# Two score pairs in flight, sums two steps behind, and finer norm and head units in a fused encoder layer

### Which function is being tuned?

```python
x = post_norm(x, swiglu_half(x, ffn1_w_gu, ffn1_w_down), ln1_g, ln1_b)   # D_MODEL 1024, D_FF 2816
z = x @ w_in                                                             # q | k | v | gu | gv
s = einsum('bqhmd,bkhmd->bhmqk', q, k) * HEAD_DIM ** -0.5                # 4 heads, 2 maps each, head dim 64
s = s - slopes * dist                                                    # ALiBi; then the chunk-causal mask
p = softmax(s)
a = einsum('bhqk,bkhe->bqhe', p[:, :, 0] - lam * p[:, :, 1], v)          # then RMS norm per head
g = gelu(gu) * (tril(W_s) @ layer_norm(gelu(gv)) + b)                    # chunks of 128 positions
x = post_norm(x, concat(a, g) @ w_out, ln2_g, ln2_b)
x = post_norm(x, cross_attention(x, mem_k, mem_v, wq, wo), ln3_g, ln3_b) # 256 memory rows, 4 heads
x = post_norm(x, swiglu_half(x, ffn2_w_gu, ffn2_w_down), ln4_g, ln4_b)
```

### What was edited?

All prompt tiles (`FAST = ORDER`) use a new attention step. Its unit issues first the sums of step i-2 and then the scores of step i, and scores take one of two pairs of banks, 3 and 4 or 0 and 1, whichever is free first. Banks 0 and 1 are two of the three that the feed-forward uses. The exponential can therefore run a whole step before its sums are issued. The gating, head-transpose and cross-attention scores take any of the banks 3, 4, 0 and 1 instead of fixed ones. Each layer norm's apply unit is split in two (`lng`, `lnb`), and the head unit `af` in two (`af`, `as`), so that other VectorE work can stand between the halves. In the cost model a unit that has no matmul is ready only when its first engine is free, the exponential starts after its own matmuls, and the feed-forward stream stands back before a residual load (`xf`) until the buffers of that load are free. The second tile's input is loaded earlier (from feed-forward unit 12 instead of from the first down-projection). The arithmetic of each element is unchanged.

```diff
+FAST = ORDER
...
 
+def behind(t):
+    return 2 if t in FAST else 1
+
...
-FOLLOW = ({0: "af", 1: "ag", 3: "afT"}, {0: "af", 2: "ag", 4: "afT"})
+FOLLOW = ({0: ("af", "as"), 1: ("ag",), 3: ("afT",)}, {0: ("af",), 1: ("as",), 2: ("ag",), 4: ("afT",)},
+          {1: ("af", "as"), 2: ("ag",), 3: ("afT",)}, {1: ("af",), 2: ("as",), 3: ("ag",), 5: ("afT",)})
 
...
-            units.append(("lnb", gi, t, b))
+            units += [("lng", gi, t, b), ("lnb", gi, t, b)]
...
-        late = FOLLOW[t % NQ > 0].get(J)
-        if h > 0 and late:
-            units.append((late, t, h - 1))
-    units += [("at", t, len(steps)), ("af", t, 3), ("ag", t, 3), ("afT", t, 3)]
+        if h > 0:
+            units += [(late, t, h - 1) for late in FOLLOW[(t % NQ > 0) + 2 * (t in FAST)].get(J, ())]
+    units += [("at", t, len(steps) + j) for j in range(behind(t))]
+    units += [("af", t, 3), ("as", t, 3), ("ag", t, 3), ("afT", t, 3)]
...
+    if u == ("xf", 1):
+        return Work([("gb", SMP, 0), ("xr", 1, SMP, 3, 0), ("xn", 0, SMP, 0)])
+    if k == "xf" and u[1] > 1:
+        return Work([("lnb", 3, u[1] - 2, b) for b in range(4)])
...
         _, gi, t = u
         last = {0: ("bns", 1, t, pairs(t) - 1), 3: ("bns", 2, t, pairs(t) - 1), 1: ("bns", "wout", t, pairs(t) - 1), 2: ("bns", "wo", t, pairs(t) - 1)}[gi]
         return Work([last], 0.0, [("DVE", 0.2 * blocks(t) + 0.2, None), ("POOL", POW, ("lnr", gi, t))])
+    if k == "lng":
+        _, gi, t, b = u
+        return Work([("lnr", gi, t)] + ([("gainS", gi)] if t == SMP and gi > 0 else []), 0.0, [("DVE", 1.3, u)])
     if k == "lnb":
         _, gi, t, b = u
-        return Work([("lnr", gi, t)] + ([("gainS", gi)] if t == SMP and gi > 0 else []), 0.0, [("DVE", 2.6, u)])
+        return Work([("lng", gi, t, b)], 0.0, [("DVE", 1.3, u)])
     if k == "lnx":
         _, gi, t, b = u
         return Work([("lnb", gi, t, b)], 0.0, [("ACT", 1.1, u)])
...
+        return Work([("gb", t, b)] + [("uT", t, g) for g in range(4)], 8 * TR + 0.1, [("DVE", DVE5, u)], [("F", None, u) if t in FAST else ("M", 4, u)])
     if k == "at":
         Q, steps, i = t % NQ, attn_steps(t), u[2]
-        deps, pe, ops, takes = [], 0.0, [], []
+        j, deps, pe, sums, ops, takes = i - behind(t), [], 0.0, 0.0, [], []
+        if j >= 0:
+            h, J = steps[j]
+            sums = 2 * (4 - max(J - 4 * Q, 0)) * MM1
+            deps += [("vS", t, h // 2), ("E", t, j)]
+            if J >= 4 * Q:
+                deps.append(("P", t, j))
+            if J == 0:
+                takes += [("M", 5 + b, ("ao", t, h)) for b in range(3)]
+            if J == 4 * Q + 3:
+                ops.append(("PE", 0.0, ("O", t, h)))
         if i < len(steps):
             h, J = steps[i]
             n = 4 - max(J - 4 * Q, 0)
-            deps += [("qT", t, h), ("kT", t, h // 2)] + ([("E", t, i - 1)] if i else [])
-            pe += 0.25
-            takes += [("M", 3, ("E", t, i)), ("M", 4, ("E", t, i))]
+            deps += [("qT", t, h), ("kT", t, h // 2)]
+            pe = 0.25
+            takes += [("P", None, ("E", t, i))] if t in FAST else [("M", 3, ("E", t, i)), ("M", 4, ("E", t, i))]
             pieces = (2 if n > 2 else 1) if h == 0 else 1
             extra = 1 if J >= 4 * Q else 0
-            ops.append(("ACT", 0.2 * (pieces + extra) + 0.215 * n, ("E", t, i)))
+            ops.append(("ACT", 0.2 * (pieces + extra) + 0.215 * n, ("E", t, i), pe + (sums if t in FAST else 0.0)))
             if extra:
                 ops.append(("DVE", 0.4, ("P", t, i)))
-        if i > 0:
-            h, J = steps[i - 1]
-            n = 4 - max(J - 4 * Q, 0)
...
-        return Work(deps, pe, ops, takes)
+        return Work(deps, pe + sums, ops, takes)
     if k == "af":
-        return Work([("O", t, u[2])], 0.0, [("DVE", 3.6, ("ao", t, u[2])), ("DVE", 2.2, None), ("POOL", POW, u)])
+        return Work([("O", t, u[2])], 0.0, [("DVE", 3.6, ("ao", t, u[2]))])
+    if k == "as":
+        return Work([("ao", t, u[2])], 0.0, [("DVE", 2.2, None), ("POOL", POW, u)])
     if k == "ag":
-        return Work([("af", t, u[2])], 0.0, [("DVE", 1.4, u)])
+        return Work([("as", t, u[2])], 0.0, [("DVE", 1.4, u)])
     if k == "afT":
-        return Work([("ag", t, u[2])], 4 * TR, [("ACT", ACT5, u)], [("M", 3, u)])
+        return Work([("ag", t, u[2])], 4 * TR, [("ACT", ACT5, u)], [("F", None, u) if t in FAST else ("M", 3, u)])
     if k == "out":
...
-            takes += [("M", 3, ("ce", t, i)), ("M", 4, ("ce", t, i))]
-            ops.append(("ACT", 2 * ACT5, ("ce", t, i)))
+            takes += [("F", None, ("ce", t, i))] * 2 if t in FAST else [("M", 3, ("ce", t, i)), ("M", 4, ("ce", t, i))]
+            ops.append(("ACT", 2 * ACT5, ("ce", t, i), pe))
...
-            if bank is None:
-                ids = [i for i in ((0, 1, 2, 5, 6, 7) if pool == "D" and self.spare else (0, 1, 2) if pool == "D" else (3, 4, 5, 6, 7)) if i not in [o[0] for o in out]]
+            if pool == "P":
+                bank = min((3, 0), key=lambda i: (max([self.now] + [self.at(self.bank[n]) for n in (i, i + 1) if n in self.bank]), self.taken.get(i, 0)))
+                out.append((bank, freed))
+                bank += 1
+            elif bank is None:
+                ids = [i for i in ((0, 1, 2, 5, 6, 7) if pool == "D" and self.spare else (0, 1, 2) if pool == "D" else (3, 4, 0, 1) if pool == "F" else (3, 4, 5, 6, 7)) if i not in [o[0] for o in out]]
...
             t = max(t, self.chunk(self.count + i, key) + LANDS)
+        if work.ops and not work.pe:
+            t = max(t, self.free.get(work.ops[0][0], 0.0))
...
-        for engine, took, ev in work.ops:
+        for engine, took, ev, *into in work.ops:
+            if into:
+                t = start + into[0] + HOP
...
-        psD = [st.enter_context(nc.psum_tensor("psd%d" % i, [128, 512], F32)) for i in range(3)]
+        psA = st.enter_context(nc.psum_tensor("psa", [128, 2, 512], F32))
+        psD = [psA[:, 0, :], psA[:, 1, :], st.enter_context(nc.psum_tensor("psd", [128, 512], F32))]
         psS = st.enter_context(nc.psum_tensor("pss", [128, 2, 512], F32))
         psO = [st.enter_context(nc.psum_tensor("pso%d" % i, [128, 512], F32)) for i in range(3)]
         PS = psD + [psS[:, 0, :], psS[:, 1, :]] + psO
+        PAIR = {0: psA, 3: psS}
...
+
+            def fixed(t, bank):
+                return None if t in FAST else bank
...
             def attention(t, i):
-                Q = t % NQ
-                steps = attn_steps(t)
-                nJ = 4 * Q + 4
+                if t in FAST:
+                    sums(t, i - 2)
+                    scores(t, i)
+                else:
+                    scores(t, i)
+                    sums(t, i - 1)
+
+            def scores(t, i):
+                Q, steps = t % NQ, attn_steps(t)
                 if i < len(steps):
                     h, J = steps[i]
                     c0 = max(J - 4 * Q, 0) * 128
-                    pss = [take(("S", t, i, m), [("E", t, i)], bank=3 + m) for m in range(2)]
+                    pss = [take(("S", t, i, m), [("E", t, i)], bank=fixed(t, 3 + m)) for m in range(2)]
                     pe.wait_ge("qT", t, h)
                     if J >= 4 * Q:
                         pe.wait_ge("kT", t, h)
                         op = e.matmul(pss[m][:, c0:TT], lhsT=kT[m * 64:(m + 1) * 64, h, J * 128:(J + 1) * 128], rhs=mr[m * 64:(m + 1) * 64, Q0 + h, c0:TT],
                                       start=True, stop=True)
                     op.then_inc(*M.inc("S", ("S", t, i)))
-                if i == 0:
+
+            def sums(t, i):
+                if i < 0:
                     return
-                h, J = steps[i - 1]
+                Q = t % NQ
+                h, J = attn_steps(t)[i]
                 lo = max(J - 4 * Q, 0)
                 if J == 0:
                     for k in range(3):
                         o_bank[k] = take(("O", t, h, k), [("ao", t, h)], bank=5 + k)
                 if J >= 4 * Q:
                     pe.wait_ge("vS", t, h // 2, lo // 2)
-                pe.wait_ge("E", t, i - 1)
+                pe.wait_ge("E", t, i)
                 if J >= 4 * Q:
-                    pe.wait_ge("diag", t, i - 1)
+                    pe.wait_ge("diag", t, i)
                 for m in range(2):
                     for qb in range(lo, 4):
                         k, c = (m * 4 + qb) // 3, (m * 4 + qb) % 3 * 129
                         op = e.matmul(o_bank[k][:, c:c + 129], lhsT=Pt[m][J % 2][:, qb * 128:(qb + 1) * 128], rhs=vS[:, J, h, :],
                                       start=J == 0 and c == 0, stop=J == 4 * Q + qb, skip_group_check=True)
-                if J == nJ - 1:
+                if J == 4 * Q + 3:
                     op.then_inc(*M.inc("O", ("O", t, h)))
 
             def cross(t, i):
                 if i < 4:
-                    pss = [take(("cs", t, i, mb), [("ce", t, i, mb)], bank=3 + mb) for mb in range(2)]
...
-                if i == len(steps):
```

(61 more changed lines are left out.)

8 lines of the change are left out of this document (removed).

### What does the profiler show before the change?

How to read it: one execution, slowest core, us unless ns; L and a number is a source line. 1 busy time by engine, 2 the same in 40 slices (tenths; PEclk the granted TensorE clock), 3 DMA queues, 4 the chain that set the end, 5 groups by cost and what they waited for, 6 DMA issues and landing times.

```text
span 3493.9 us, 62948 instructions; the slowest of 8 cores (3464.6 to 3493.9 us)
## 1 busy us (share of the span) xinstructions
PE 3153.0 (90%) x23380; PEld 1972.4 (56%) x23380; DVE 1696.2 (49%) x3493; ACT 1049.9 (30%) x1568; POOL 251.6 (7%) x409
## 2 busy tenths in 40 slices
PE   7888877998999899999988999999999999996787
PEld 3654644464656465555755746565565656564555
DVE  3243644546343654445627564555545555336433
ACT  1032133422144223443232222423234232443310
POOL 1110101110000000000001010110100000000000
PEclk9999989999999999999999999999999999997799
DMA  8988757886777555435596597665854445435473
GB/s 168 189 172 185 189 123 165 173 189 187 211 193 186 170 170 166 130 121 167 179 216 152 179 211 210 175 178 162 214 166 133 139 144 169 151 116 168 134 265 133
DMA packets 182735, 598.03 MB, mean 171 GB/s; under 512 B 21794, under 2 KB 34212, under 8 KB 176936
## 3 DMA queue, kind: packets, MB, share of 16 engines
q1 hardware_dynamic: 136872, 457.94, 38.8%
q0 software_dynamic: 45568, 136.08, 24.4%
HBM read 642.57 MB, written 87.43 MB: 209 GB/s over the span
## 4 chain that ended last, share of the span: by engine, by line
PE 71%; DMA 11%; DVE 10%; issue 4%; ACT 2%; SPq 0%; DVEq 0%; POOL 0%; ACTq 0%; POOLq 0%
PE psd L993 26%; PE psd L1040 15%; PE pso L1107 5%; PE pso L1095 4%; PE pso L1254 4%; PE pss L1095 4%; DVE sb_r L1611 3%; PE pss L1107 3%; PE pss L1236 3%; DMA scr_dn<-sb_ring 2%; DVE sb_r L1614 2%; DMA sb_ring<-w_gu 1%; DMA sb_ring<-scr_gu 1%; DMA sb_ring<-scr_dn 1%; PE pso L1278 1%
## 5 line engine op out<-in xcount | busy, mean ns | idle before, releaser
L993 PE MATMUL psd<-sb_xb,sb_ring 128*128 128x512 bf16 x5400 | 1277.8, 384 | 79.1 <-DVE sb_sg L1625 25.5
L993 PEld LDWEIGHTS psd<-sb_xb,sb_ring 128*128 128x128 bf16 x5400 | 509.5, 99 | 627.0 <-issue 124.0
L1040 PE MATMUL psd<-sb_ring,sb_hT 128*128 128x256 bf16 x5280 | 647.3, 277 | 21.9 <-DMA sb_ring<-scr_dn 9.6
L1040 PEld LDWEIGHTS psd<-sb_ring,sb_hT 128*128 128x128 bf16 x5280 | 517.5, 99 | 93.5 <-issue 24.3
L1421 ACT ACTIVATE sb_sg<-psd 128x512 f32<-128x512 f32 x332 | 198.0, 596 | 909.8 <-PE psd L993 878.3
L1625 DVE SCALAR_TENSOR_TENSOR sb_sg<-sb_sg,psd 128x512 f32<-128x512 f32 x332 | 226.0, 685 | 381.8 <-ACT sb_sg L1421 381.6
L1566 ACT ACTIVATE sb_P<-pss,sb_alibi 128x512 bf16<-128x512 f32 (+3 forms) x344 | 287.4, 853 | 241.9 <-PE pss L1236 239.8
L1630 DVE TENSOR_TENSOR sb_hT<-psd,sb_sg 128x512 bf16<-128x512 f32 x343 | 235.5, 689 | 247.3 <-PE psd L993 245.9
L1585 DVE SCALAR_TENSOR_TENSOR sb_r<-psd,sb_r 128x512 f32<-128x512 f32 (+1 forms) x135 | 88.5, 658 | 409.1 <-PE psd L1040 366.1
L1254 PE MATMUL pso<-sb_vSb,sb_P 128*128 128x129 bf16 x2176 | 184.2, 226 | 38.5 <-DVE sb_P L1732 30.4
L1254 PEld LDWEIGHTS pso<-sb_vSb,sb_P 128*128 128x128 bf16 x2176 | 128.1, 99 | 102.7 <-issue 96.7
(11 more groups left out here) (234 smaller groups left out, 2915.5 us busy)
## 6 DMA issues: line engine op xcount, KB each, us to landing
sb_ring<-scr_gu SPq DMA_DIRECT2D x298, 512.0 KB, 4.3
sb_ring<-scr_dn SPq DMA_DIRECT2D x150, 512.0 KB, 4.0
sb_ring<-w_gu POOLq DMA_DIRECT2D x76, 512.0 KB, 7.6
sb_gb<-lng SPq DMA_DIRECT2D x32, 1024.0 KB, 8.3
sb_ring<-scr_win SPq DMA_DIRECT2D x61, 512.0 KB, 5.0
scr_gu<-sb_ring SPq DMA_DIRECT2D x44, 512.0 KB, 6.7
sb_ring<-w_dn POOLq DMA_DIRECT2D x37, 512.0 KB, 7.9
sb_r<-xp SPq DMA_DIRECT2D x32, 512.0 KB, 7.2
```

Source lines behind the costliest of these rows:

```text
L993: op = e.matmul(acc["gu"][:, 0:T], lhsT=s[:, c:c + 128], rhs=src[:, kc, 0:T], start=kc == 0, stop=kc == KC - 1)
L1040: op = e.matmul(acc[pr][:, b % 2 * 256:b % 2 * 256 + 256], lhsT=h[:, fc, b * 128:(b + 1) * 128], rhs=s[:, lin % 8 * 256:lin % 8 * 256 + 25 ...
```

### How long did it take before?

| | |
|---|---|
| time, median of 3 (us) | 3506.96 (3503.18 to 3744.8) |
| profiled execution, its own time (us) | 3495.44 |
| its span on the slowest core (us) | 3493.9 (all cores: 3464.6 to 3493.9) |
| mean granted TensorE clock by core | 0.958 to 0.963 |
| TensorE busy (us) | 3153.0 |
| VectorE busy (us) | 1696.2 |
| ScalarE busy (us) | 1049.9 |
| GpSimd busy (us) | 251.6 |
| HBM over the span | 209 GB/s |

### What was expected?

The prediction took TensorE to bound the kernel. Its terms summed as 30 + 15 + 24 + 15 - 15 = 69 us, taken from 3507 us to give 3438 us, with a range of 3385 to 3505 us.

### What happened to the run time?

Faster: a run takes 1.6% less time than it did.

| | before | after |
|---|---|---|
| time, median (us) | 3503.18 | 3450.23 |
| ratio after to before, 95% interval | | 0.9836 [0.9806, 0.9867] |
| span of the profiled execution, slowest core (us) | 3493.9 | 3446.3 |
| TensorE busy, same core (us) | 3153.0 | 3138.7 |
| mean granted clock by core | 0.958 to 0.963 | 0.957 to 0.963 |

The kernel became 1.64% faster, 53 us. Times from here on, of the experiments too, are medians of the runs in which neither die took over 1% longer than the other at a lower granted clock; by that measure the changed kernel takes 3449 us and the kernel before 3498 to 3509 us in the four sets of runs.

A forecast was written before the change was run, and what follows sets the result against it.

The forecast's parts named there:

- TensorE bounds the kernel and the matmuls stay: Whole kernel: TensorE is busy 3153.0 of 3493.9 us, at most 340.9 us can be won, and no matmul is removed.
- Denser attention finishes earlier and leaves feed-forward work for the chains behind it, worth 45 us beside the last tile: From 3000 to 3400 us: 30 us of 67.6 us standing still won back, and some 15 us by the clock.
- Half of the mask and score waits, 24 us, in the rest: Outside the stretches at the ends: half of 48.7 us of TensorE's waits for mask and exponential goes, 24 us.
- 15 us back between 400 and 600 us: From 400 to 600 us, TensorE stands still 46.4 us; the freer queue ahead of the residual load may give 15 us.
- 15 us for shared banks and bursts of weights: A loss of 15 us: the feed-forward shares two of its three banks, and weights are asked for in denser bursts.

### Why was the prediction right in its number and wrong in its parts?

Main cause: the gain of 53 us (3503 to 3450 us) comes from cutting long VectorE units in two, together with the new attention (two pairs of banks for the scores, sums two steps behind), less what a rule of the planner takes back. With the attention of before, split units and no such rule the kernel took 3434 us, about 70 us less than before (0.9792 of it). With the new attention, whole units and no rule it took 3486 us (0.9956). With both and no rule it took 3406 us (0.9724): 80 us less than with whole units, 28 us less than with the attention of before. The rule, that a unit without a matmul waits in the plan until its first engine is free (the first-engine rule), made it 3449 us, 43 us more.

Why the split pays: before the change a whole norm stood on VectorE as one block of eight operations, 10.4 us, and whatever came behind it in the fixed order had to wait, up to 10.59 us for a mask multiply of 0.42 us. The waits for the mask fell from 30.4 to 3.0 us, but they do not show what the split is worth: with the new attention and whole units they were 0.3 us, with the attention of before and split units 1.3 us. They are nearly gone in every variant, and all of these also have the change's smaller planner lines. What the split changes with the new attention kept, and no rule, is the feed-forward's waits behind VectorE, 55.4 us with whole units and 21.8 us with split ones (38.3 us before the change), and the scores' for the exponential, 10.4 and 0.6 us. TensorE stands still 244 us in place of 292 us (medians over the cores), and each core's time at 1.2 GHz is 184 us in place of 220 us. That these make up the 80 us is likely and not shown term by term.

- **TensorE bounds the kernel and the matmuls stay.** Right. Its busy time went from 3153.0 to 3138.7 us, and its standing still over the span from 340.9 to 307.6 us.
- **Denser attention finishes earlier and leaves feed-forward work for the chains behind it, worth 45 us beside the last tile.** Right in its first half, wrong in its second. From its first to its last score matmul the last tile's attention took 135.2 us in place of 185.0 us, and TensorE stood still 6.8 us in it in place of 23.8 us (medians over the cores). But from there to the last matmul, which now took 304.7 us in place of 283.7 us, TensorE stood still 61.1 us, where it had been 45.5 us: the feed-forward work that was left did not fill the chains behind the attention. The two together are 67.9 us of standing still in place of 69.3 us. So the last tenth of TensorE's work shrank only from 402.9 to 394.3 us, 8.6 us. With one pair of banks instead of two it took 419.3 us, so the second pair is worth 25 us there; with the attention of before and the split units it had grown to 409.9 us without the rule and 419.8 us with it. The new attention mostly paid back what the reordering of VectorE had cost there.
- **Half of the mask and score waits, 24 us, in the rest.** Too small. Nearly all of these waits went (48.7 to 3.6 us, with 4.4 us of waits of the sums for their exponential as a new term), and the prediction did not count the feed-forward's own waits behind VectorE, which fell from 38.3 to 6.6 us. The middle of the work, from 25% to 90%, took 45.5 us less. It also named the wrong part of the change for the middle: with the new attention but whole units and no rule the middle took 2138.5 us, longer than before (2125.2), while with the attention of before, split units and no rule it took 2049.6 us.
- **15 us back between 400 and 600 us.** Wrong in sign. In that stretch TensorE stood still 51.2 us in place of 46.4 us, and the first quarter took 7.6 us more (915.3 to 922.9 us). Loading the second tile's input at its old place did not cure it (930.3 us); taking the first-engine rule out did (902.8 us). What the freer queue ahead of the residual load is worth was not run alone.
- **15 us for shared banks and bursts of weights.** Not seen as such: the feed-forward waited 5.1 us for an exponential that had to free a shared bank, and with the attention scores kept off the two shared banks the middle took 2076.9 us, with them shared 2079.7 us. No run separates the bursts of weights. The cost that was there was another: held back by the rule, the norm's row blocks started 6.7 us apart on VectorE instead of 3.6 us, and TensorE's waits for normalised rows were 77.0 us instead of 53.3 us on the slowest cores.

The number came out near by luck, as the misses offset each other: the end gave 36 us less than forecast and the start 23 us less, the middle 21 us more, and the cost of 15 us did not show. Together the three sections gave 46 us on the median core against a forecast of 69 us; the median of the launch times, set by the slowest core and counted from 3507 us, fell to 3450 us, 12 us above the forecast of 3438 us. What stays open: how much of the 70 us of the split units with the attention of before belongs to the small planner changes that came with them, since these were not run on their own (with the new attention they and it together gave only some 15 us), and by what steps the rule slows the start.

### What carries over to other kernels?

In a kernel whose engines walk one fixed order, the largest piece of work on a side engine sets how long the bounding engine can be held up: look for rows where a long wait is put down to a very short operation, and cut what stands ahead of that operation, for example with other work placed between its pieces. Do not take the wait that shows the problem best for the one that the cut is worth: here the 30.4 us of waits for the mask were gone in every variant, and the feed-forward's waits were those that the cut changed. Once it is cut, leave the pieces free to be queued early; a planner rule that holds them back until their engine is idle took back 43 of the 97 us that cutting and new attention had gained together. And price every part of a compound change by itself, as here one part cost nearly as much as the whole gained.

### What did the runs show of the hardware?

Less standing still bought more than its own length. With split units, the new attention and no rule that holds units back, the first two cores look like this (span and mean granted clock), against 3446.3 us at 0.958 and 3437.2 us at 0.957 with the rule:

```profile
core 0: 3395.5 us, clock 0.971
core 1: 3386.1 us, clock 0.971
```

By the medians over all cores TensorE stood still 20 us less (264 to 244 us) but the span shrank by 43 us. The time at the lower level of 1.2 GHz fell from 261 to 184 us. Fewer gaps and a higher granted clock went together here, and the other 23 us are the same matmuls in less time, more of them at 2.4 GHz. The two did not always go together: with one pair of banks TensorE stood still 281 us, less than the 298 us of the kernel before, yet TensorE was at the lower level for 340 us against 265 us. So standing still and granted clock have to be read side by side.
